# The lag of the second rows behind the first rows in two gathered expert layers: sixteen steps made nineteen

### What does this kernel compute?

```python
def peer_ffn(h, w_q, sub_keys, u_tab, v_tab):
    blocks = h.reshape(-1, PEER_BLOCK, d)              # PEER_BLOCK = 128
    def one_block(xb):
        q = (xb @ w_q).reshape(PEER_BLOCK, PEER_HEADS, 2, PEER_HALF)
        s = jnp.einsum('thpd,pkd->thpk', q, sub_keys).astype(jnp.float32)
        s1, i1 = lax.top_k(s[:, :, 0], PEER_TOPK)      # PEER_TOPK = 16
        s2, i2 = lax.top_k(s[:, :, 1], PEER_TOPK)
        ...
        top_s, pos = lax.top_k(cand_s, PEER_TOPK)
        idx = jnp.take_along_axis(cand_i, pos, axis=-1)
        wts = jax.nn.softmax(top_s, axis=-1).astype(xb.dtype)
        act = jax.nn.gelu(jnp.einsum('thkd,td->thk', u_tab[idx], xb)) * wts
        return jnp.einsum('thk,thkd->td', act, v_tab[idx])
    return lax.map(one_block, blocks).reshape(bsz, t, d)
```

### What was edited?

A constant `LAG = 3` is added. In step `j` of unit `u` the second row handled is now row `j - 3` of unit `u - 1`, or, in the first three steps, row `j + 13` of unit `u - 2`. The second half of the diagonals is made at step 6 instead of 3. A block's PSUM sum begins, and its end (`finish`) starts, three steps later, inside the loop over steps. The last round of each stage has three further steps after it that hold second rows alone. The number of gathers, dots, diagonals and matmuls and the ring of 13 slots stay as they were.

```diff
+LAG = 3
...
-        for u in range(len(units) + 1):
+        for u in range(len(units) + 2):
             while u + 1 < len(units) and units[u + 1][0] not in self.prepared:
                 next(rest)
             nxt = self.route(l, u + 1, *units[u + 1]) if u + 1 < len(units) else iter(())
-            if u:
+            if 0 < u <= len(units):
                 b, h = units[u - 1]
-                if h == 0:
-                    self.block_begin(l, b)
                 if h == 7:
                     names = ("mod", "peer", l, 5, b), ("ln_g", l, 1, b), ("ln_b", l, 1, b)
...
-            for j in range(16):
+            for j in range(16 if u <= len(units) else LAG):
                 if u < len(units):
                     self.u_gather(l, u, j)
                     self.u_dot(l, u, j, units[u][0])
-                if u:
-                    if j == 3:
-                        self.diagonals(l, u - 1, 1)
-                    self.v_gather(l, u - 1, j)
-                    if j % 2:
-                        self.v_sum(l, u - 1, j - 1, b, h)
+                if j == LAG + 3 and u:
+                    self.diagonals(l, u - 1, 1)
+                old, k = u - 1 - (j < LAG), (j - LAG) % 16
+                if old >= 0:
+                    b, h = units[old]
+                    if h == 0 and k == 0:
+                        self.block_begin(l, b)
+                    self.v_gather(l, old, k)
+                    if k % 2:
+                        self.v_sum(l, old, k - 1, b, h)
+                    if h == 7 and k == 15:
+                        for _ in ends:
+                            pass
+                        ends = self.finish(l, b, *names)
+                        next(ends)
...
-            if u and h == 7:
-                for _ in ends:
-                    pass
-                ends = self.finish(l, b, *names)
-                next(ends)
```

### What does the profiler show before the change?

The page is one execution under the profiler, slowest core; times in us unless marked ns, Lnnn a source line. Parts: engine busy times, 40 slices in busy tenths (PEclk is TensorE's granted clock), DMA queues, the critical chain, the costliest instruction groups (busy, mean ns, idle before and its releaser), DMA issues.

```text
span 3625.0 us, 34897 instructions
## 1 busy us (share of the span) xinstructions
PE 2599.7 (72%) x12824; PEld 1190.7 (33%) x12824; DVE 2063.4 (57%) x5112; ACT 518.7 (14%) x1007; POOL 1521.2 (42%) x1609
## 2 busy tenths in 40 slices
PE   6688877665566765655679475556655898999998
PEld 1233222111112321211154221112311485766765
DVE  0357777656667667866313477667889446222411
ACT  1111011101012211100022111001120113020200
POOL 0035566646666666666500156665566310000000
PEclk8889888878668887667789677667876899999999
DMA  8789999999999999999822589998999876677677
GB/s 310 262 306 364 357 392 377 403 401 402 366 364 371 366 367 364 345 367 372 317 104 87 201 332 400 367 366 320 395 372 329 305 279 255 212 256 253 221 247 263
DMA packets 363160, 1154.25 MB, mean 318 GB/s; under 512 B 33713, under 2 KB 33969, under 8 KB 361965
## 3 DMA queue, kind: packets, MB, share of 16 engines
q0 software_dynamic: 231632, 847.42, 61.7%
q1 hardware_dynamic: 130940, 304.36, 23.5%
q10 hardware_dynamic: 416, 0.23, 0.0%
HBM read 1150.74 MB, written 1.15 MB: 318 GB/s over the span
## 4 chain that ended last, share of the span: by engine, by line
PE 36%; DVE 26%; DMA 19%; POOL 8%; issue 8%; ACT 2%; another core or an unknown queue 2%; SPq 0%; DVEq 0%; ACTq 0%; POOLq 0%
DVE BIG L1960 10%; DMA BIG<-in_p_v_dram,IDX 9%; POOL BIG L2364 8%; PE PS L1093 6%; PE PS L1159 6%; PE PS L1363 6%; PE PS L1381 6%; DMA BIG<-in_p_u_dram,IDX 6%; PE PS L1257 2%; PE PS L1351 2%; DVE SC L2158 1%; DMA WR<-in_w_mod_dram 1%; PE PS L1121 1%; DVE I L1884 1%
## 5 line engine op out<-in xcount | busy, mean ns | idle before, releaser
L1159 PE MATMUL PS<-BIG,DG 64*64 64x512 f32 x6144 | 1059.3, 813 | 647.4 <-DMA BIG<-in_p_v_dram,IDX 493.7
L2364 POOL DMA_INDIRECT BIG<-in_p_u_dram,IDX x768 | 739.0, 962 | 1014.9 <-ACT SCU L1526 245.1
L1960 DVE CUSTOM_DVE_ANT_0 BIG<-BIG,PS 128x1024 f32<-128x1024 f32 x768 | 927.7, 1214 | 305.6 <-DMA BIG<-in_p_u_dram,IDX 257.6
L2364 POOL DMA_INDIRECT BIG<-in_p_v_dram,IDX x768 | 739.0, 962 | 339.3 <-issue 171.8
L1159 PEld LDWEIGHTS PS<-BIG,DG 64*64 64x64 f32 x6144 | 275.7, 168 | 1317.8 <-issue 1154.2
L1093 PE MATMUL PS<-WR,HT 128*128 128x512 f32 x640 | 294.6, 614 | 9.6 <-DMA WR<-in_a_w_in_dram 6.2
L1363 PE MATMUL PS<-HT,WR 128*128 128x128 f32 x2048 | 254.4, 284 | 4.9 <-DVE mv L1808 4.4
L1363 PEld LDWEIGHTS PS<-HT,WR 128*128 128x128 f32 x2048 | 245.2, 199 | 15.1 <-issue 9.0
L1381 PE MATMUL PS<-WR,BIG 128*128 128x512 f32 x512 | 225.3, 595 | 0.0
L1093 PEld LDWEIGHTS PS<-WR,HT 128*128 128x128 f32 x640 | 122.2, 196 | 173.8 <-issue 164.0
L1381 PEld LDWEIGHTS PS<-WR,BIG 128*128 128x128 f32 x512 | 96.6, 191 | 116.9 <-issue 116.6
(11 more groups left out here) (320 smaller groups left out, 2709.8 us busy)
## 6 DMA issues: line engine op xcount, KB each, us to landing
WR<-in_mlp_w_dram SPq DMA_DIRECT2D x128, 1024.0 KB
WR<-in_w_mod_dram SPq DMA_DIRECT2D x48, 1024.0 KB
WR<-in_b_w_in_dram SPq DMA_DIRECT2D x18, 1024.0 KB
WR<-in_a_w_in_dram SPq DMA_DIRECT2D x16, 1024.0 KB
WR<-in_p_w_q_dram SPq DMA_DIRECT2D x16, 1024.0 KB
BIG<-in_p_u_dram,IDX POOLq DMA_INDIRECT x768
BIG<-in_p_v_dram,IDX POOLq DMA_INDIRECT x768
BIG<-in_dsa_w_dram POOLq DMA_DIRECT2D x12, 1024.0 KB, 7.6
```

The source lines that it names most:

```text
L1159: mm = self.e.matmul(pv[64 * i:64 * i + 64, 2 * r + n, :], dg[p, :], row[p, n * 512:n * 512 + 512], start=h == 0 and j == 0, stop=h == 7 a ...
L1960: self.e.tensor_tensor_reduce(row, row, xp, 1.0, 0.0, ALU.mult, ALU.add, m.ACTV[:, u % 4, j:j + 1]).then_inc(*self.done("dot", l, u, j))
L2364: self.e.indirect_dma_start(row, None, m.A[f"p_{table}"], bass.IndirectOffsetOnAxis(ap=m.IDX[:, u % 4, j:j + 1], axis=0)).then_inc(*m.GR.l ...
```

### What were the times without the change?

| | before |
|---|---|
| median of three runs | 3506.03 us |
| span of the profiled execution | 3625.0 us |
| TensorE matmul busy | 2599.7 us (72%) |
| VectorE busy | 2063.4 us (57%) |
| GpSimd busy | 1521.2 us (42%) |
| ScalarE busy | 518.7 us (14%) |
| moved by DMA | 1154.25 MB, mean 318 GB/s |
| of it by the gathers' queue | 847.42 MB |

### Did it help?

The kernel needs nearly the same time, 0.35% more.

| | before | after |
|---|---|---|
| median | 3511.84 us (20 runs) | 3522.09 us (20 runs) |
| ratio to before | 1 | 1.0035, 95% interval 1.0027 to 1.0043 |
| span of the profiled execution | 3625.0 us | 3521.5 us |

The kernel became slower by 0.35% by the ratio, about 12 us; the two medians are 10.3 us apart. The forecast was 3492 us with 3512 us as its upper end.

The account below looks back on a forecast made before the run. It took the DMA engines in the two gather stages as closest to setting the pace. It counted 14 us gained and tails about 0, and forecast 3492 us (range 3462 to 3512), without writing out the sum.

Parts of the forecast that it names:

- A part of the DMA's missing share comes back: Both gather stages: at most 42 us, about 3% of some 1,400 us gather-only time, could return; a third counted, 14 us.
- TensorE's waits for diagonals vanish: At the boundary of two heads: diagonals ready first, waits nearly go; 33 us, scaled to both stages 55 us, mostly off the path.
- The tails cost about 0: After each stage's last dots: three more second-row steps run alone, TensorE needing no more than the DMA, about 0.
- The other side: Both stage ends: VectorE or later block ends finish last (two times 4.3 us), saturated DMA returns nothing: 3518 us; no separate chance.

### Why was the prediction wrong?

Second rows are the gathered rows of the second table, which TensorE sums by pairs; the lag is how many steps they stand behind the first rows.

- **A part of the DMA's missing share comes back, 14 us: this is the step that failed.** The forecast said that the DMA engines come closest to setting the pace, at a share of 0.96 to 0.98 and about 365 GB/s, and that up to 3%, 42 us, could come back, of which it counted a third. Those shares came from the disturbed part of one profiled execution of the kernel before, 3625 us long where its runs take 3500 to 3518. The same profile showed 402 GB/s at a share of 1.03 from 700 to 900 us, just ahead of the stretches that were read, and the span stood beside the measured time from the start. With the lag set back to sixteen steps in the new loop, an undisturbed profile shows 409 GB/s at 1.03 in a window of nothing but gathers, and the changed kernel the same 409 at 1.03. The windows with other work in them stay below that (379 to 401 GB/s), but as much with the new lag as with the old. What came back was nothing: with the new lag in the first stage alone the kernel took 3511.34 us, with the old lag 3511.5 us. The Trainium skill, DMA: Bandwidth & Descriptors, section Bandwidth, gives 435 GB/s as the ceiling of the fabric and 425 GB/s for one large load on a single core; the trace agrees in that 409 GB/s is close under both.
- **TensorE's waits for diagonals vanish: right, and worth nothing.** From 300 to 1,650 us they were 18.9 us with the old lag and not listed with the new one, while its waits for the rows themselves went from 357.9 to 370.2 us. The time of the kernel with the new lag in the first stage alone says that nothing was gained by it: TensorE waits for the rows where it waited for the diagonals.
- **The tails cost about 0: wrong in the second stage.** The reading behind it, 3.7 us of TensorE for four second rows, was off by two: 6144 products over 768 second rows are eight a row, so the group of 16 is one pair of rows. In the first stage's tail that did no harm: the pairs there take 1.95 us, one every 2.56 us as the rows land, each after a wait of some 0.6 us. The second stage's cost isn't the three further steps either: with the rows caught up before the last dots, so that sixteen and not nineteen are left after them, the kernel still took 3522.6 us.
- **The other side, slower at 3518 us because of block ends three steps later at both stage ends: the direction and nearly the size, not the place.** The first stage adds nothing. With the new lag in the second stage alone the kernel took 3519.83 us.

**The main cause.** The cost lies in the second expert stage, where the second block's mixer (other work of the model, one piece a step) shares TensorE's and VectorE's queues with the rows. With the new lag TensorE waits longer for second rows at the end of that stage, and the kernel goes on only after the last sum. From the mixer's readout, matrix products near its end, to the last sum TensorE needed 60.2 and 60.0 us in two profiles with the old lag in this stage and 66.5 and 66.4 us in two with the new one. The products in the stretch are the same, and its idle time, nearly all of it for second rows, was 3.4 and 4.6 us against 10.1 and 9.2. These 6.3 us are over half of the 10.6 us between the medians (3511.5 us with the old lag in the new loop, 3522.09 with the new one), and most of the 7.5 us by which the whole second stage is longer in the profiles, means of two each.

Why the rows come later there was only argued. With the old lag TensorE waited 7.96 us for the diagonals ahead of the readout, and one wait of 3.42 us for rows followed; with the new one the waits for rows after the readout add up to 10.1 us, and only then begin the last 33 us, in which it is busy without a gap. That looks as if the removed wait came back later. But with the mixer alone three steps later a wait of 9.86 us for diagonals stood ahead of the readout too, and TensorE still idled 8.9 us after it. The other argument is that at an equal second row three more first rows stand ahead in the queue, at 1.28 us each (0.52 MB at 409 GB/s) an estimated 3.8 us of the 6.3. It doesn't follow the lag as it should: with two and four further steps the stretch took 65.5 and 64.9 us.

Both must be late for the full cost. With the rows sixteen steps behind and the mixer alone three steps later the kernel took 3506.52 us; with the rows nineteen steps behind and the mixer on time 3513.91 us. In both, the stretch from the mixer's drive products, an early piece of it, to its readout took 250 and 249 us instead of 254 to 261, which covers the longer tail. What makes it shorter when the two are shifted against each other is open; the mixer's pieces come every second step, as do the pair sums, and both shifts were odd. A phase alone isn't the cause: lags of two and four further steps, which change none, gave 3521.17 and 3529.8 us (ratios 1.0029 and 1.0061). The growth from two to four steps is not placed, nor are the 3 us that the medians differ by beyond the profiles; two profiles of the same second stage differ by as much.

### What carries over to other kernels?

Compare the span of a profiled execution with the unprofiled times before a share of it enters a sum: a "missing" 3% of DMA can be the disturbance itself, and another window of the same profile can show it. Here, with the ring of slots full, making the diagonals earlier against the rows didn't remove TensorE's wait but changed what it is put down to. And a longer lag in a software pipeline was paid here where the pipeline ends beside other work on the same in-order queue; look there too, and count the products of one step before pricing that tail.

### What did the runs show of the hardware?

One core's gathers of 4 KB rows, 128 rows to a request, ran at 409 GB/s over a window of 200 us with nothing else on the queues, in each of the ten undisturbed profiles. In the disturbed execution of the kernel before, such a window (1,500 to 1,700 us) moved 366 GB/s with the DMA engines' share at 0.97 instead of 1.03: the share fell by 6% where the rate fell by 10%, so read the GB/s beside it. Where other work comes every second step, the stretch of some 255 us that holds it took 249 to 253 us in the three kernels in which it was shifted by one or three steps against the rows, and 254 to 261 us in those where it was not; that the odd shift is the reason was not shown.
